# The last gate tile of a windowed attention, cut over its last three steps

## The edit

TensorE: gate(15) is no longer one piece of 24 matmuls in step 13. `gate_part` issues k steps 0 to 3 in step 13 (12 matmuls), 4 and 5 in step 14 (6), 6 and 7 in step 15 (6), each between turn and values, into the same PSUM bank. The unit is done after the last part.

ScalarE: the tanh of gate 15 moves from step 14 to behind turned(15) in step 15. VectorE: scaled_in of gate 15 moves from the head of step 14 to step 15, where it is the only operation; gate_pool(7), the gate's product with the pooled part, moves from step 14 to between low(3) and mixed(5) of the output projection's input. mixed(0) now waits for one gate_pool and one tanh fewer, and mixed(7) for the last gate_pool.

```diff
@@ ScalarE, step n @@
-                if 1 <= n < 15:
+                if 1 <= n < 14:
                     gate(n + 1)
                 if n < 14:
                     exps(n + 2)
+                if n == 15:
+                    gate(15)
@@ TensorE @@
+            def gate_part(i, ks):
+                u = U_GATE + i
+                if ks.start == 0:
+                    pe.wait_ge(S["tile_read"], 18 + i - 1)
+                    pe.wait_ge(split_done[u % 4], rounds(u))
+                for k in ks:
+                    for n, (w, h) in enumerate(((w_hi, h_hi5), (w_hi, h_lo5), (w_lo, h_hi5))):
+                        last = mm(ps[:, i % 2, :], w[u % 4][:, k, :], h[:, k, :], start=(k == 0 and n == 0), stop=(k == KT - 1 and n == 2))
+                if ks.stop == KT:
+                    last.then_inc(unit_done[u % 4], 1)
@@ TensorE, step n @@
                 turn(n)
-                if n < 14:
+                if n < 13:
                     gate(n + 2)
+                else:
+                    gate_part(15, (range(0, 4), range(4, 6), range(6, 8))[n - 13])
...
                 values(n)
@@ VectorE, step n @@
-                if 1 <= n < 15:
+                if 1 <= n < 14:
                     scaled_in(U_GATE + n + 1, (n + 1) % 2)
+                if n == 15:
+                    scaled_in(U_GATE + 15, 1)
...
-                if 7 <= n < 15:
+                if 7 <= n < 14:
                     gate_pool(n - 7)
@@ VectorE, mixed(f) @@
                 if f == 0:
-                    dve.wait_ge(S["gp_done"], 8)
+                    dve.wait_ge(S["gp_done"], 7)
                     dve.wait_ge(S["o_read"], 7)
-                    dve.wait_ge(S["tile_read"], 34)
+                    dve.wait_ge(S["tile_read"], 33)
                 if f == 3:
                     attn_out(15)
+                if f == 5:
+                    gate_pool(7)
+                if f == 7:
+                    dve.wait_ge(S["gp_done"], 8)
```

## The computation

```python
z = rmsnorm(x, attn_norm) @ w_in
gates = sigmoid(z[..., o4:] + b_gate)        # 2048 columns = 16 tiles of 128
g_pool, g_attn = gates[..., :1024], gates[..., 1024:]
a = pool_mixer(u_pool, w_pool, pool_scale)   # windowed means, then a product
b = swa_sink_attention(q, k, v, sinks)       # window 128, 16 heads, 4 blocks
x = x + (g_pool * a + g_attn * b) @ w_out
```

## Baseline

| | |
|---|---|
| runs (us) | 1423.43, 1424.31, 1422.36 |
| profiled execution | 1422.94 us, span 1421.1 us |
| TensorE busy | 1363.8 us, 96% |
| VectorE busy | 712.7 us, 50% |
| ScalarE busy | 440.5 us, 31% |
| GpSimd busy | 900.4 us, 63% |
| mean granted TensorE clock | 0.992 |

### Its profile

The page is one execution under the profiler, slowest core; times in us unless marked ns, Lnnn a source line. Parts: engine busy times, 40 slices in busy tenths (PEclk is TensorE's granted clock), DMA queues, the critical chain, the costliest instruction groups (busy, mean ns, idle before and its releaser), DMA issues.

```text
span 1421.1 us, 20886 instructions
## 1 busy us (share of the span) xinstructions
PE 1363.8 (96%) x7492; PEld 1112.5 (78%) x7492; DVE 712.7 (50%) x1151; ACT 440.5 (31%) x886; POOL 900.4 (63%) x1042
## 2 busy tenths in 40 slices
PE   7999999899999999999899999899999999999996
PEld 5877777688888887888778886659788888888884
DVE  7878767743444445113668875595554111211113
ACT  3354544422212122111345455634433111111111
POOL 6856655377777777777465854414367777777772
PEclk9999999999999999999999999999999999999998
DMA  5321311133323222323121111000022323232321
GB/s 195 106 87 59 104 60 60 45 104 108 102 89 103 93 99 89 104 89 103 45 74 60 46 60 49 27 1 2 30 89 75 117 89 103 90 103 91 101 89 60
DMA packets 31888, 113.78 MB, mean 80 GB/s; under 512 B 3536, under 2 KB 3920, under 8 KB 31696
## 3 DMA queue, kind: packets, MB, share of 16 engines
q1 hardware_dynamic: 31680, 112.72, 24.0%
q10 hardware_dynamic: 144, 0.18, 0.0%
HBM read 110.79 MB, written 2.10 MB: 79 GB/s over the span
## 4 chain that ended last, share of the span: by engine, by line
PE 84%; DVE 8%; ACT 3%; issue 3%; POOL 1%; DMA 1%; SPq 0%; DVEq 0%; POOLq 0%; ACTq 0%
PE ps L1099 40%; PE ps L1351 19%; PE ps L1489 6%; ACT arena L581 2%; PE ps L1118 2%; PE ps L1371 2%; PE ps L1153 1%; PE ps L1463 1%; PE ps L1269 1%; PE ps L1184 1%; PE ps L1443 1%; PE ps L1289 1%; PE ps L1251 1%; POOL w_lo L494 1%; PE ps L1162 1%
## 5 line engine op out<-in xcount | busy, mean ns | idle before, releaser
L494 POOL TENSOR_TENSOR w_lo<-raw,w_hi 128x256 fp32r<-128x256 f32 (+1 forms) x804 | 647.7, 836 | 42.6 <-ACT w_hi L581 26.6
L486 POOL TENSOR_SCALAR w_hi<-raw 128x1024 fp32r<-128x1024 f32 (+1 forms) x188 | 203.4, 1082 | 387.1 <-issue 344.3
L1099 PE MATMUL ps<-h_hi,w_hi 128*128 128x512 f32 x912 | 361.9, 397 | 1.2 <-POOL w_lo L494 1.0
L1099 PE MATMUL ps<-h_lo,w_hi 128*128 128x512 f32 x912 | 355.2, 390 | 0.0
L1099 PE MATMUL ps<-h_hi,w_lo 128*128 128x512 f32 x912 | 355.1, 389 | 0.0
L1099 PEld LDWEIGHTS ps<-h_hi,w_hi 128*128 128x128 f32 x912 | 171.2, 188 | 40.7 <-issue 3.2
L1099 PEld LDWEIGHTS ps<-h_lo,w_hi 128*128 128x128 f32 x912 | 171.2, 188 | 37.9 <-issue 3.0
L1099 PEld LDWEIGHTS ps<-h_hi,w_lo 128*128 128x128 f32 x912 | 171.2, 188 | 35.7
L581 ACT ACTIVATE arena<-ps 128x512 f32<-128x512 f32 (+6 forms) x192 | 89.0, 500 | 223.6 <-PE ps L1153 74.8
L1351 PE MATMUL ps<-g_hi,w_hi 128*128 128x512 f32 x400 | 155.7, 389 | 0.9 <-DVE arena L2119 0.9
L581 ACT ACTIVATE arena<-arena 128x512 f32<-128x512 f32 (+6 forms) x194 | 102.4, 531 | 174.1 <-DVE arena L2519 119.2
(11 more groups left out here) (299 smaller groups left out, 1930.4 us busy)
## 6 DMA issues: line engine op xcount, KB each, us to landing
raw<-in_w_stream SPq DMA_DIRECT2D x204, 512.0 KB, 3.5
out<-xT SPq DMA_DIRECT2D x8, 256.0 KB, 2.1
xT<-in_x_t SPq DMA_DIRECT2D x1, 1056.0 KB, 8.3
xT<-in_x_t SPq DMA_DIRECT2D x1, 792.0 KB, 6.2
arena<-in_cst SPq DMA_DIRECT2D x1, 528.0 KB, 4.4
C<-in_cst SPq DMA_DIRECT2D x1, 448.0 KB, 9.6
xT<-in_x_t SPq DMA_DIRECT2D x1, 264.0 KB, 3.7
arena<-in_pos SPq DMA_DIRECT2D x1, 256.0 KB, 3.6
```

Of the source, the lines that this page charges most:

```text
L486: pool.tensor_scalar(w_hi[j][:, k0:KT, :], raw[j % 2][:, k0:KT, :], 1.0, 1.0, ALU.mult, ALU.mult).then_inc(S["pool_step"], 1)
L494: low = pool.tensor_tensor(w_lo[j][:, k:k + n, :], raw[j % 2][:, k:k + n, :], w_hi[j][:, k:k + n, :], ALU.subtract)
L1099: last = mm(dst[p], w[:, k, :], h[:, k, cols], start=(k == 0 and n == 0), stop=(k == KT - 1 and n == 2))
```

## Forecast, written ahead of the run

TensorE, busy 96% of the span, bounds the kernel, with VectorE's mixed/low chain holding tile_pair. Filled waits are given back and GpSimd's split makes the end 2.1 us later: 1422.94 + 2.1 = 1425.0, or 1425.5 beside the median; range 1422.4 to 1427.3.

## Timing with the edit

Change in run time: +0.23%.

The changed kernel takes 1426.4 us (median of 14 runs, 1425.07 to 1429.12) against 1422.92 us for the kernel before in the same comparison: ratio 1.0023, 95% interval 1.0016 to 1.0030, so 2.3 to 4.3 us more. In a second comparison it was 1426.25 against 1423.42 us, ratio 1.0019 (1.0010 to 1.0028). 1425.5 was forecast, with 1422.4 to 1427.3 as the range. The profiled execution took 1425.07 us with a span of 1423.3, 2.2 more than before.

The account below looks back on a forecast made before the run.

Parts of the forecast that it names:

- step 1: TensorE, gate(15) cut to 12 + 6 + 6 matmuls: new idle of 1.0 us before turn(14), turn(15) 2.4 us earlier.
- step 2: Gate's tail: VectorE idles from 263.4 until scaled_in(15) at 266.39, mixed(0) follows at 267.00, tanh wait ends at 267.8.
- step 3: VectorE alone on its port: low(0) done at 269.09, gate_pool(7) costs 0.6 in the chain, end 0.1 us earlier.
- step 4: GpSimd's split of unit 39 falls on mixed and low, taking turns: low(1) 2.20 later, last matmul 2.1 us later.
- bounds of 0 and 3.2: Limits of the port delay: 0 if VectorE never waits, 3.2 us if the whole split goes ahead of VectorE.
- Rival A: No contention beside GpSimd's split: mixed and low keep 0.69 us, total 1423.3 us; chance 0.18.
- rival C: GpSimd keeps its port through w_hi and four subtractions while mixed(0) is queued: end 3.1 later, 1426.5 us; chance 0.12.
- Rival B: Filled waits carry through: tile_pair starts right after values(15), 3.3 us of waits gone, total 1420.2 us; chance 0.08.

Follow-up runs that it names:

- mixing-first kernel: Changed kernel with mixed(0), mixed(1), low(0) and mixed(2) issued ahead of scaled_in(15) on VectorE: median 1423.21 us against 1423.35 before, stage 25.13 us.
- split held: Changed kernel with GpSimd's split of unit 39 held until the last low is done: median 1423.9 us against 1423.42 before, stage 25.94 us.
- wait filled: Changed kernel with 28 identity matmuls into an unread bank between values(15) and tile_pair: median 1427.4 us against 1423.42 before, stage 28.20 us.
- late split: Kernel before with only GpSimd's split of unit 39 held until normalise(15) is done: median 1425.01 us against 1423.42 before, stage 27.80 us.

## Looking back

### Why the prediction was right

- **TensorE's parts (step 1).** Measured from turn(13), values(13), turn(14), turn(15) and values(15) were forecast at +3.63, +5.66, +8.94 and +11.21; they came at +3.63, +5.67, +8.96 and +11.23. The new wait was 0.95 (1.0 forecast).
- **The tail (step 2).** scaled_in(15) at +11.34 (forecast +11.32); the wait for the tanh never ended last, low(0) did. The mixing-first kernel shows that the order was what put it there.
- **Without the port (step 3).** Forecast 0.1 less than before, and the run with the split held gave it.
- **The port (step 4).** low(1) was forecast 2.20 later by the port, the end 2.1 later in all. Measured: low(1) 17.58 us after turn(13) with the split and 15.32 without, so 2.26, and the end 2.17 later. The lengths are those of VectorE and GpSimd taking turns, which the forecast assumed between the bounds of 0 and 3.2. Of the waits, 3.13 us came for low(0) (about 3 forecast). Rival A needed 0.69 for mixed beside a split, rival C a mixed(0) that ends at 270; both are out: mixed(0) and mixed(1) were over at 269.0. Rival B, with tile_pair right behind values(15), is out by the 3.13 us. (Its 1420.2 leaves out the 0.5 that the other times have; beside the median it is 1420.7.)
- **Two pages of the Trainium skill.** In the Trainium skill, "Advanced Engine Details and Errata", section "VectorE Performance Modes", the note under Mode Summary says that GpSimd and two-port VectorE instructions block each other. It doesn't say that these are the only ones. The prediction read it so, and read so it does not hold here: 1.21 against 0.69 us for a tensor_tensor with two SBUF inputs. The Trainium skill's "SBUF — State Buffer", section "Who interferes with whom", lets such an operation contend with a GpSimd operation that reads SBUF; the trace agrees, with the same 1.21 against 0.69.
- **What was missed.** The clock. It made two of the forecast waits (0.8 and 0.5 for low(1) and low(2)) into 0.28 and none, and left the end where it was. It also means that the one trace of before on which the sum rests had been a good one: the mean of its four stages is 26.8, 1.4 us less than the changed kernel's, while the medians differ by 2.8 and 3.5.
- **How far the traces carry.** The six traced executions differ by less than the medians do: the four of before took 1423.9 us on average, the two of the changed kernel 1425.7, only 1.7 more. Single executions of one kernel spread over about 4 us, so two and four of them can't place a difference to better than about a microsecond (an estimate from that spread). The 1.4 us doesn't contradict the medians. Outside the stage the traces of before took 1394.7 to 1396.2 us and those of the changed kernel 1395.1 and 1396.3 (span less stage), which shows no second place. Both kernels' traces have stretches at half clock there too, near 687, 925 to 945, 965 and 1055 us.
- **The clock of the timed runs.** Each run has its mean granted clock on record. In the second comparison the changed kernel's runs at 0.988, 0.989 and 0.991 took 1427.5, 1426.4 and 1425.3 us on average (3, 5 and 3 runs), those of before 1424.6, 1424.7 and 1422.4 (4, 4 and 3): 1.7 to 2.9 us more at the same clock. The mean clock is lower by 0.0007 in the changed kernel, which is some 0.4 us by a straight line through the runs of before (an estimate). So a lower clock doesn't explain the longer medians. The mechanism and its 2.2 us at full clock are shown; 1425.5 was forecast and 1426.4 measured, and what makes up that 0.9 us stays open.
- **Luck.** The trace of before on which the forecast rests was one at full clock. Beside the second trace of before, the changed kernel's stage shows no loss at all.

### What to carry to other kernels

Before moving the last use of a buffer, ask which engine waits for it to come free, and what that engine's work will then fall on: here a weight split that nobody edited moved by 4.9 us onto five VectorE operations. Work that fills waits on the bound engine gains only if what feeds the next stage is not queued behind the filler's own tail; put that feed first, and then hold back the unhurried neighbour. And one trace is not a level: compare a stage over several before taking tenths from it.

### What the runs showed of the hardware

- VectorE operations with two SBUF inputs (128x512 float32) beside GpSimd's 128x256 subtractions took 1.10 to 1.22 us in both traces of the changed kernel and in the one with the wait filled, and 1.09 to 1.23 with the mixing first; alone they take 0.69. GpSimd's four took 4.44 to 4.47 instead of 2.81 to 2.83 there (4.05 with the mixing first, 4.23 in the kernel before, where they met fewer operations). The lengths fit one of each in turn. An operation that met a split only in part took less: gate_pool(6) 0.89 in the kernel before. With a PSUM input VectorE's operations kept their time beside a split: 0.70 for scaled_in(15) in the changed kernel, 0.69 for attn_out(15) with the mixing first.
- The granted clock went to half in or behind waits of quite different length: 3.13 us in both traces of the changed kernel, 1.27 us in the kernel before with the late split, and 1.17 and 1.18 us in the second and third trace of before, where the first and the fourth with the same waits stayed at 1.0. It also stayed at 1.0 behind the 1.85 us of the changed kernel with the split held. What the fall costs depends on what is late: nothing in the changed kernel's stage (28.20 at full clock, 28.21 and 28.20 with it), 2.2 and 0.8 us in the second and third trace of the kernel before.
